# Feed-forward start: eight gate and up column blocks open at once, a quarter of the rows at a time, with partial sums copied out of PSUM and back by ScalarE

**Profile.** How to read it: one execution, slowest core, us unless ns; L and a number is a source line. 1 busy time by engine, 2 the same in 40 slices (tenths; PEclk the granted TensorE clock), 3 DMA queues, 4 the chain that set the end, 5 groups by cost and what they waited for, 6 DMA issues and landing times.

```text
span 1988.3 us, 24412 instructions
## 1 busy us (share of the span) xinstructions
PE 1878.7 (94%) x8550; PEld 1546.7 (78%) x8550; DVE 1377.0 (69%) x1735; ACT 847.4 (43%) x1040; POOL 0.2 (0%) x4
## 2 busy tenths in 40 slices
PE   1779999999999999979999997999999999999998
PEld 1568888888887878867887776888888888788886
DVE  6877777777777777779886887777644444544444
ACT  3134444444443444364445545544444444444443
POOL 0000000000000000000000000000000000000000
PEclk9879999999999999989999998999999999999999
DMA  9878888888887878849895385788866666656663
GB/s 369 313 280 275 270 268 273 290 281 285 285 281 280 272 267 316 307 123 323 291 314 190 107 283 193 239 281 274 268 190 189 190 190 190 189 176 194 191 193 134
DMA packets 254920, 488.19 MB, mean 246 GB/s; under 512 B 17414, under 2 KB 19836, under 8 KB 254588
## 3 DMA queue, kind: packets, MB, share of 16 engines
q1 hardware_dynamic: 253968, 486.66, 73.7%
q10 hardware_dynamic: 876, 0.53, 0.1%
HBM read 485.04 MB, written 2.10 MB: 245 GB/s over the span
## 4 chain that ended last, share of the span: by engine, by line
PE 85%; DVE 7%; DMA 3%; DVEq 3%; ACT 1%; issue 1%; ACTq 0%; SPq 0%
PE pair L1261 27%; PE pair L1263 27%; PE pair L1262 27%; PE tps L1301 2%; DVEq L782 2%; DVE start_acc L793 2%; DMA raw<-in_w_ada 2%; DVE w_lo L774 2%; DVE acc L793 1%; DMA raw<-in_w_down 1%; PE mps L1330 1%; PE tps L1341 1%; ACT w_hi L460 0%; DVE x L970 0%; DMA raw<-in_w_in 0%
## 5 line engine op out<-in xcount | busy, mean ns | idle before, releaser
L774 DVE TENSOR_TENSOR w_lo<-raw,w_hi 128x1024 fp32r<-128x1024 f32 x634 | 770.6, 1219 | 463.1 <-ACT w_hi L460 458.2
L460 ACT ACTIVATE w_hi<-raw 128x1024 fp32r<-128x1024 f32 x634 | 668.6, 1056 | 968.8 <-PE pair L1263 523.3
L1261 PE MATMUL pair<-w_hi,h_hi 128*128 128x512 f32 (+1 forms) x1792 | 707.8, 395 | 37.6 <-DVE w_lo L774 35.4
L1263 PE MATMUL pair<-w_hi,h_lo 128*128 128x512 f32 (+1 forms) x1792 | 700.3, 391 | 0.0
L1262 PE MATMUL pair<-w_lo,h_hi 128*128 128x512 f32 (+1 forms) x1792 | 700.2, 391 | 0.0
L1261 PEld LDWEIGHTS pair<-w_hi,h_hi 128*128 128x128 f32 x1792 | 339.9, 190 | 112.5 <-issue 38.0
L1263 PEld LDWEIGHTS pair<-w_hi,h_lo 128*128 128x128 f32 x1792 | 339.5, 189 | 70.5
L1262 PEld LDWEIGHTS pair<-w_lo,h_hi 128*128 128x128 f32 x1792 | 340.0, 190 | 67.8 <-issue 0.2
L793 DVE SCALAR_TENSOR_TENSOR acc<-raw,c_col,acc 128x512 f32<-128x512 f32 x420 | 315.7, 752 | 49.9 <-DMA raw<-in_w_ada 16.9
L1261 PE MATMUL pair<-w_hi,hid_hi 128*128 128x512 f32 x704 | 276.1, 392 | 1.5 <-DVE w_lo L774 1.3
L1263 PE MATMUL pair<-w_hi,hid_lo 128*128 128x512 f32 x704 | 274.1, 389 | 0.0
(11 more groups left out here) (157 smaller groups left out, 667.2 us busy)
## 6 DMA issues: line engine op xcount, KB each, us to landing
raw<-in_w_ada SPq DMA_DIRECT2D x288, 512.0 KB, 4.7
raw<-in_w_gate SPq DMA_DIRECT2D x176, 512.0 KB, 3.9
raw<-in_w_up SPq DMA_DIRECT2D x176, 512.0 KB, 3.8
raw<-in_w_down SPq DMA_DIRECT2D x176, 512.0 KB, 4.0
raw<-in_w_in SPq DMA_DIRECT2D x56, 512.0 KB, 4.6
raw<-in_w_o SPq DMA_DIRECT2D x32, 512.0 KB, 5.4
raw<-in_w_uq SPq DMA_DIRECT2D x6, 512.0 KB, 4.4
raw<-in_w_in SPq DMA_DIRECT2D x8, 320.0 KB, 3.3
```

Of the source, the lines that this page charges most:

```text
L460: nc.scalar.activation(w_hi[:, w % HI_RING, :, 0:n], raw[:, r % RING, :, 0:n], ACT.Copy).then_inc(hi_ready, 1)
L774: nc.vector.tensor_tensor(w_lo[:, r % RING, :, 0:n], raw[:, r % RING, :, 0:n], w_hi[:, w % HI_RING, :, 0:n], ALU.subtract).then_inc(raw_us ...
L1261: nc.tensor.matmul(o, hi, wh, start=first and kk == 0, stop=False)
L1263: ins = nc.tensor.matmul(o, lo, wh, start=False, stop=last and kk == 1)
```

**Starting point.**

| what | value |
|---|---|
| median time of 3 runs (range) | 1986.41 us (1984.61 to 1990.19) |
| profiled execution, time / span | 1990.05 / 1988.3 us |
| busy share: TensorE / VectorE / ScalarE | 94% / 69% / 43% |
| 60 to 80 us: TensorE busy of 20 us, granted clock | 12.44 us, 0.77 |
| 100 to 120 us: the same | 12.08 us, 0.57 |
| 140 to 160 us: the same | 20.00 us, 0.94 |
| 225 to 269 us: TensorE busy of 44 us, matmuls, clock | 44.00 us, 202, 1.00 |
| 225 to 269 us: DMA rate | 279 GB/s |
| 20 to 40 us: DMA rate | 408 GB/s |
| first matmul of the fourth group of W units | 137.29 us |

**Reference program.**

```python
mod = silu(c) @ w_ada + b_ada                    # (1, 9 * 2048)
sh1, sc1, gt1, sh2, sc2, gt2, sh3, sc3, gt3 = split(mod, 9)
h = rmsnorm(x, g_ffn1_pre) * (1 + sc1) + sh1     # (256, 2048)
y = (silu(h @ w1_gate) * (h @ w1_up)) @ w1_down  # inner width 5632
x = x + 0.5 * gt1 * rmsnorm(y, g_ffn1_post)
...                                              # mixer, second feed-forward
```

**Change tried.** The four quarters of modulation stay, but an A unit now holds one row chunk of shift and one of scale, so that one sum per quarter is kept where there were two. Beside the later three quarters run 48 W units in place of 12, about one W for one A. They belong to eight column blocks (four of gate, four of up), all opened in the first turn with the first four row chunks; turns two to four add four chunks each. Only two PSUM pairs exist, so in the first three turns ScalarE copies each pair to SBUF after two units (`partial`) and copies it back into PSUM before the next turn adds to it (`put_back`). These first four gate and up blocks have 8 A units between them where blocks two to four had 24; the down product takes 16 A units per block where it took 12.

```diff
+OPEN = 8
+OPEN_FF = OPEN // 2
...
+def woven(text):
+
+    return [(kind, text[:n].count(kind)) for n, kind in enumerate(text)]
...
-    pl["pre"] = [Block(at, mixed(16, [8, 10, 12, 14] if e else []), 0) for e in range(4)]
+
+    pl["pre"] = [Block(at, woven(text), 3 * OPEN * (e == 1)) for e, text in enumerate(
+        (16 * "A", "AAAW" + 9 * "AW" + 2 * "AAW", 16 * "AW", 16 * "AW" + 4 * "W"))]
...
-    pl["gu1"] = [Block(at, gu_ada if b else pattern(4, []), 2) for b in range(FB)]
-
-    pl["down1"] = [Block(at, pattern(22, list(range(4, 16))), 1, at["a"] // 8 - (n % 2)) for n in range(DB)]
+    open_q = at["a"] // 8
+    pl["gu1"] = [Block(at, woven(text), 2, open_q) for text in ("WWAWAW", "WWAWAW", "WWAWWA", "WWAWAW")]
+    pl["gu1"] += [Block(at, gu_ada, 2) for b in range(OPEN_FF, FB)]
+
+    pl["down1"] = [Block(at, pattern(22, list(range(4, 20))), 1) for n in range(DB)]
...
-        with nc.sbuf_tensor("start_acc", [P, 2, 2, 2, NB], F32) as start_acc:
-            pass
+
+        chunk = SEQ
+        with ExitStack() as start:
+            start_acc = start.enter_context(nc.sbuf_tensor("start_acc", [P, 2, 2, NB], F32))
+            start.enter_context(nc.sbuf_tensor("start_gap", [P, 8 * chunk], F32))
+            part = [start.enter_context(nc.sbuf_tensor("part0", [P, OPEN_FF, TT, NB], F32))]
+            start.enter_context(nc.sbuf_tensor("start_gap2", [P, (FF // P - 16) * chunk], F32))
+            part.append(start.enter_context(nc.sbuf_tensor("part1", [P, OPEN_FF, TT, NB], F32)))
...
+        def start_weight(w):
+
+            for b in pl["pre"] + pl["gu1"]:
+                if w < b.w_end:
+                    return b, w - b.w
+
+        def partial(v):
+
+            return part[v % OPEN // OPEN_FF][:, v % OPEN_FF]
...
+            both = A["w_ada"].rearrange("(p j) (v n) -> p j v n", j=KD, n=D)
+
+            def start_unit(w):
+
+                turn, at, half = w // (2 * OPEN), w // 2 % OPEN, w % 2
+                v = A["w1_up" if at % 2 else "w1_gate"].rearrange("(k p) n -> p k n", p=P)
+                k, c0 = 4 * turn + 2 * half, at // 2 * NB
+                return v[:, k:k + 2, c0:c0 + NB], NB, None
 
             for e, b in enumerate(pl["pre"]):
                 for n, (kind, u) in enumerate(b.seq):
                     if kind == "A":
-                        load_ada(b, n, u, e)
+                        load(b.r + n, both[:, u, 0:2, e * NB:(e + 1) * NB])
                     else:
-                        w = A["w1_gate" if u < 2 else "w1_up"].rearrange("(k p) n -> p k n", p=P)
-                        k = (e - 1) * 4 + 2 * (u % 2)
-                        load(b.r + n, w[:, k:k + 2, 0:NB])
-                    if e == 0 and n == 5:
+                        load(b.r + n, start_unit(b.w + u)[0])
+                    if e == 0 and n == 1:
                         for t in range(TT):
                             sp.dma_start(x[:, t, :], A["x"][t * P:(t + 1) * P, :]).then_inc(x_landed, 16)
+            for b in pl["gu1"][:OPEN_FF]:
+                stream(b, lambda u: start_unit(b.w + u))
...
+            def start_hi(w):
+                b, u = start_weight(w)
+                hi_unit(b, u)
+
+            def put_back(v):
+
+                act.drain()
+                for t in range(TT):
+                    ins = nc.scalar.activation(pair[v % 2][:, t, :], partial(v)[:, t, :], ACT.Copy)
+                ins.then_inc(restored, 1)
+
+            modulate_piece(0, "mod1", HR["ffn1"], 0)
+            start_hi(0)
+            modulate_piece(1, "mod1", HR["ffn1"], 0)
+            for w in range(1, 4):
+                start_hi(w)
+            for v in range(4 * OPEN):
+                turn, at = v // OPEN, v % OPEN
+                if v < 4 * OPEN - 2:
+                    start_hi(2 * v + 4)
+                    start_hi(2 * v + 5)
+                if turn < 3 and at == OPEN - 3:
+                    for cp in (2 * turn + 2, 2 * turn + 3):
+                        modulate_piece(cp, "mod1", HR["ffn1"], 0)
+                if turn < 3:
+                    act.wait_ge(w_used, 2 * v + 2)
+                    for t in range(TT):
+                        ins = nc.scalar.activation(partial(v)[:, t, :], pair[v % 2][:, t, :], ACT.Copy)
+                    ins.then_inc(evac[v % 2], 1)
+                elif at % 2 == 0:
+                    t0 = tp["hid1"] + at
+                    if at:
+                        hi_hid(t0 - 2, (at // 2 - 1) * 4)
+                    silu(pl["gu1"][at // 2], t_prev=t0 if at else None, w=2)
+                elif v < 4 * OPEN - 2:
+                    act.wait_ge(evac[v % 2], v // 2 + 1)
+                if OPEN <= v + 2 < 4 * OPEN:
+                    put_back(v + 2)
...
+            def start_ada(b, n, j, e):
+
+                r, total = b.r + n, start_acc[:, e % 2]
+                dve.wait_ge(raw_landed[r % RING], landed(r))
+                if j == 0:
+                    ins = nc.vector.tensor_scalar(total, raw[:, r % RING], c_col[:, 1, 0:1], None, ALU.mult)
+                else:
+                    dve.drain()
+                    ins = nc.vector.scalar_tensor_tensor(total, raw[:, r % RING], c_col[:, 1, j:j + 1],
+                                                         total, ALU.mult, ALU.add)
...
+            def small_tiles():
+
+                dve.wait_ge(small_landed, SMALL)
+                nc.vector.tensor_copy(msk[:, 0, :], ident)
+                nc.vector.tensor_copy(msk[:, 1:3, :], y[:, 0, 2 * P:4 * P].rearrange("p (m q) -> p m q", m=2))
+                dve.wait_ge(cols_full, 1)
+                nc.vector.tensor_copy(col[:], mps[:, 1, 0:V_ROWS]).then_inc(setup, 1)
+                dve.wait_ge(setup, 1)
+
             for n in range(16):
-                ada_unit(pre[0], n, n, start=start_acc[:, 0])
-
-            dve.wait_ge(small_landed, SMALL)
-            nc.vector.tensor_copy(msk[:, 0, :], ident)
-            nc.vector.tensor_copy(msk[:, 1:3, :], y[:, 0, 2 * P:4 * P].rearrange("p (m q) -> p m q", m=2))
-            dve.wait_ge(cols_full, 1)
-            nc.vector.tensor_copy(col[:], mps[:, 1, 0:V_ROWS]).then_inc(setup, 1)
-            dve.wait_ge(setup, 1)
-            power(N_X0, D, 2)
-            refine(N_X0)
+                if n == 2:
+                    small_tiles()
+                if n == 6:
+                    power(N_X0, D, 2)
+                if n == 7:
+                    refine(N_X0)
+                start_ada(pre[0], n, n, 0)
...
+                    turn, place = divmod(pre[e].w + u, 2 * OPEN)
+                    if e == 1 and (kind, u) == ("A", 2):
+                        quarter_columns(0)
+                    if kind == "A":
+                        start_ada(pre[e], n, u, e)
+                        continue
+                    if place < 2 and turn == 0:
+                        lo_piece("mod1", place, h_hi, h_lo)
+                    if place == 0 and turn:
+                        lo_piece("mod1", 2 * turn, h_hi, h_lo)
+                        lo_piece("mod1", 2 * turn + 1, h_hi, h_lo)
+                    if place == 2 * OPEN - 2:
+                        quarter_columns(turn + 1)
+                    lo_unit(pre[e], u)
+            lo_piece("mod1", 6, h_hi, h_lo)
+            lo_piece("mod1", 7, h_hi, h_lo)
+            for n, b in enumerate(pl["gu1"][:OPEN_FF]):
+                run(b, {3: lambda: hidden(pl["gu1"][n - 1])} if n else None)
+                if n:
+                    lo_hid(tp["hid1"] + 2 * (n - 1), TH["hid1"] + 2 * (n - 1), 4 * (n - 1))
...
-                    for row in range(2):
-                        ins = nc.tensor.matmul(mps[:, 0, k:k + 1], start[:, k // 4, row, c], ones[:, 0:1],
-                                               start=row == 0, stop=row == 1)
+                    ins = nc.tensor.matmul(mps[:, 0, k:k + 1], start[:, k // 4, c], ones[:, 0:1], start=True, stop=True)
...
+            turn_x(tp["mod1"], XN["ffn1"], 0)
             sum_columns(pre[0], start=start_acc[:, 0])
-
-            for e, b in enumerate(pre[1:] + pl["gu1"][:1]):
-                for cp in (2 * e, 2 * e + 1):
-                    turn_x(tp["mod1"], XN["ffn1"], cp)
-                for u in range(4):
-                    cp = 2 * e + u % 2
-                    pe.wait_ge(h_ready, HR["ffn1"] + cp + 1)
-                    unit(b, u, h_hi, h_lo, 2 * cp, u // 2, cp == 0, cp == 7)
-                if b.sums:
-                    sum_columns(b, start=start_acc[:, (e + 1) % 2])
+            turn_x(tp["mod1"], XN["ffn1"], 1)
+
+            for v in range(4 * OPEN):
+                turn, at = v // OPEN, v % OPEN
+                if turn == 0:
+                    bank_free(v)
+                else:
+                    pe.wait_ge(restored, v - OPEN + 1)
+                for half in range(2):
+                    b, u = start_weight(2 * v + half)
+                    if at == 0:
+                        pe.wait_ge(h_ready, HR["ffn1"] + 2 * turn + half + 1)
+
```

(111 more changed lines are left out.)

**After the run.** Faster: a run takes 0.69% less time than it did.

The changed kernel takes 1974.99 us (median of 4 runs, 1973.29 to 1976.52) against 1987.93 us for the kernel before (4 runs): a ratio of 0.9931, 95% interval 0.9920 to 0.9943, so 13 us or 0.7% faster. The forecast was 1962 us, 1944 to 1979.

A forecast was written before the change was run, and what follows sets the result against it. TensorE, starved by the start's order, was taken as the bound: 238 us without stalls plus about 18 of stalls ends near 256 instead of 282, 26 us earlier, less 2 in the down product. Forecast 1962 us, 1944 to 1979.

The forecast's parts named there:

- TensorE starves in the start: Start of the kernel before: TensorE has only 12 weight units before 137.29 us and stops about 8 us ahead of a quarter.
- The length without stalls: Start of the changed kernel: 64 units cost 179 us, transposes and column sums some 17, first unit near 42: 238 us.
- the forecast had 282 us: Kernel before, end of four column blocks: 137 us, plus four units of 2.8 us, plus three blocks of 44.4 us.
- The cause of the stalls: Start: ScalarE waits 3.9 us for a late weight load, casts (1.06 us), only then saves and restores pairs (four times 0.59).
- The size of the stalls: Start: 7.7 us per pair against 5.6 us of other work, some 1 us over 24 pairs, about 18 us; end near 256.
- the clock would hold: Start: TensorE's clock was expected to hold, since stops of 2 us kept the matmul at 0.39 us.
- The other side that the forecast named: Start: stalls of 4 us per pair drop the clock, the start lasts 300 us, the kernel 2004 us; slower had 0.05.
- The down product: Down product: four more modulation units per block may give back 2 us.

**Why the prediction was right in kind and short in two terms.**

**The main cause.** The kernel is faster because TensorE has weights to work on while the modulation of the start is loaded: it reaches the end of the fourth column block 22.6 us earlier (262.28 us, before 284.85). The new form of the modulation alone gave 7.3 us of that in its profile (1983.37 us for the whole kernel, 4.8 us less than before), the moved weight units with the rest of the new start 15.3 us. Of the 22.6 us, 22.3 reach the first down product; it gave back 6.2 us (251.9 us, before 245.8), and 2.5 us more were lost behind it, which leaves the 13.6 us of the span.

**TensorE starves in the start: right.** The prediction said that stops of about 8 us ahead of each quarter bound the kernel there. With the modulation in its new form and the order as before, TensorE still stood still for 10.2 to 10.3 us ahead of each of three quarters; in the start of the changed kernel no stop behind the first unit is longer than 3.22 us.

**The length without stalls: right, first as a sum and then as a run.** The sum of 64 units, transposes and column sums had block four end at 238 us. With ScalarE's copies moved ahead of the second cast it ended at 239.14 us, though the first unit started at 45.54 us and not at 42 as the sum had it: the rest of the sum was a little long. For the kernel before, the forecast had 282 us, and it was 284.85: the four units from 137.29 us on were priced at full clock, and the granted clock was 0.50 for the first 4.7 us of them.

**The cause of the stalls: right, with one term left out.** The prediction had weight loads issued late, ScalarE waiting for one and only then saving and putting back a pair. The trace shows TensorE waiting 19.1 us for these two copies and, behind the first unit, for nothing else. What it left out is the modulation of the next rows, 3.2 us of ScalarE's work that also stood ahead of the copies in two of the four long stops. Moving the copies ahead of both took 24 us off the kernel (1951.08 us against 1974.99), with TensorE busy 99.81 of 100 us instead of 87.45. Loads and VectorE ran faster in it, at 328 instead of 290 GB/s and with 80 instead of 70 us busy, so they had not been the limit. The Trainium skill, in "PSUM — Partial Sum Buffer", section "Engine vs sequencer instructions", says that ScalarE works its queue strictly first in, first out; this trace agrees, with copies of 1.07 and 1.12 us held back by a cast that waited 1.60 us for its load.

**The size of the stalls: near for TensorE's waits, in part by luck, and too small with the clock.** The prediction added 18 us of stalls, from some 1 us per pair over 24 pairs. Its own figures do not give that: the parts that it lists (a load of 3.9 us, a cast of 1.06 us, four half copies of 0.59 us) add to 7.3 us and not to its 7.7, and 7.7 us against 5.6 us of work on the other pair leaves 2.1 us per pair, which over 24 pairs is 50 us. The trace shows twelve stops, none longer than 3.22 us, 19.1 us in all. That 18 us came close to it is luck.

The step that failed is the clock. From a stop of 2 us that had left the matmul at 0.39 us, the prediction took it that the clock would hold; four stops, of 2.60 to 3.22 us, were longer than that row showed, and behind them the granted clock was 0.51 to 0.57 and the matmuls came 0.43 us apart, not 0.23. Four such stretches of about eight matmuls cost some 6 us by estimate. The other side that the forecast named, stalls that drop the clock, thus came true in these four places and not for the whole start. Moving ScalarE's copies ahead gave 23.1 us in the start, 5 us more than the 18 us. The first unit also came at 45.02 us, not at 42. Block four ended at 262.28 us and not at 256.

**The down product: the term that missed most.** 2 us were allowed for four more modulation units per block; it was 6.2 us. With 16 of them left out the down product went back to 245.2 us and the kernel to 1968.09 us. Neither an eighth of the bytes (250.8 us) nor an eighth of VectorE's columns (250.5 us) in the last four units of a block brought that back, so the price of such a unit is not in the size of its load alone nor of its sum alone; the two together were not tried. That it lies in the ring slots that the units hold, ahead of weights, is an inference and was not shown.

**What stays open.** From the end of the down product to the end of the kernel the changed kernel took 2.5 us more. Over the seven profiled kernels of this study that stretch took from 1138 to 1142 us, also where nothing in it differs, so no cause is named. The moved weight units were not tried apart from the earlier loads of `x` and of the small tiles, nor the cast apart from the modulation of rows when ScalarE's copies were moved ahead of both.

In the sum, a gain of 26 us less 2 was forecast, and 22.3 less 6.2 and 2.5 came. The time lies in the range, 13 us above the likeliest case.

**What to carry to other kernels.**

When an engine in the middle of the chain does two jobs, put the one that frees a buffer ahead of the one that waits for a load or that is needed only later: here the same copies cost 19 us of TensorE's waits in one order and 0.9 in the other. An overlap that moves work into a starved stretch should be priced by the next engine's order of work, pair by pair, and the units moved out of it should be priced where they land, by the waits there and not by bytes. Before a gain is credited to an overlap, run the cheaper arithmetic that came with it alone (here a third of what the start gained, by one profile each).

**What the runs showed of the hardware.**

Behind stops of 2.60 to 3.22 us in a stream of matmuls TensorE's granted clock fell, at once or within 1.5 us, to its lower level (0.51 to 0.57 over 3 to 4 us). Behind stops of 1.08 to 1.68 us in the same start, and of 1.92 to 2.14 us in the kernel before, it stayed at 1.00. Four such falls cost about 6 us by estimate. In the kernel before the clock also fell with no stop of that length: it was 0.81 and then 0.50 while TensorE ran 32 column sums of one column each and the transposes behind them (129.3 to 135.6 us). A copy of a pair's half from SBUF into PSUM took ScalarE 593 ns and the way back 585 ns for 128 x 512 elements. The Trainium skill, in "ScalarE: Activation LUTs", section "Step-by-step: what each stage is for", says that ScalarE reaches PSUM faster than SBUF; in the length of these instructions no run here shows it. The loads kept a mean of 328 GB/s over 100 us with TensorE busy 99.81 us of them, beside the copies.
